# A hybrid encoder layer on eight cores: other sizes for the groups of inner channel blocks in both feed-forward stages

## The chip, the cores and the metric

The kernel runs as one program on the 8 cores of one Trainium2 chip. Each core works on its own share of the requests and no core waits for another. A time is the device time, in microseconds (us), of the slowest core; lower is better. The engines of a core are TensorE (PE in the rows; PEld is its weight load), VectorE (DVE), ScalarE (ACT), GpSimd (POOL) and SyncE (SP). The last two mostly issue the transfers (DMAs) here.

## What is computed

One layer of a streaming encoder, for 2112 rows per core (2048 prompt rows and two times 32 sample rows) of 1024 channels: feed-forward 1, a mixing part (causal convolution and a gated recurrence), attention over 256 memory tokens, feed-forward 2, a last normalization. Only the two feed-forward parts matter here. Their inner width is D_FF = 2816, which is 22 blocks of 128 channels.

```python
def swiglu(x, w_gate, w_up, w_down):
    return (jax.nn.silu(x @ w_gate) * (x @ w_up)) @ w_down

x = x + 0.5 * swiglu(rms_norm(x, w['ffn1_norm']), w['ffn1_w_gate'], w['ffn1_w_up'], w['ffn1_w_down'])
# convolution, recurrence, output projection, attention
x = x + 0.5 * swiglu(rms_norm(x, w['ffn2_norm']), w['ffn2_w_gate'], w['ffn2_w_up'], w['ffn2_w_down'])
```

## The kernel before

**Order of the work.** The stages follow each other: feed-forward 1 (in code stage p = 0, here "stage one"), the convolution stage, the recurrence, attention, feed-forward 2 (p = 1, "stage two"). The whole residual (`xres`) stays in SBUF during a feed-forward stage. Each engine has its own instruction list, and semaphores order them against each other.

**Groups, bands, items.** The 22 inner blocks are cut into six groups. `FG` (line 26) lists for each group its first block and its number of blocks. The 2112 rows are cut into five bands (`FB`, `FT`, lines 27 and 28) of 512, 512, 512, 384 and 192 columns, which are 4, 4, 4, 3 and 2 row tiles; the last tile, number 16, is only 64 high. A pair (group, band) is an item; `ITEMS` (line 297) lists all 30, group by group and in each group band 0 to 4. Items 15 to 19 are group 3, items 20 to 24 group 4, items 25 to 29 group 5. `U` (lines 299 to 302) counts the hidden blocks before an item: each item has as many as its group has blocks. `DN` (lines 300 to 303) counts the down outputs before an item: two for each row tile, whatever the group's size.

**One item on TensorE** (`ffn` in `pe`, from line 799). `gate_up(i)` makes for each block of the group 8 gate matmuls (line 847) into one of the banks ps_ta, ps_tb, and 8 up matmuls (line 864) into one of ps_tc, ps_td. `down(i)` makes for each row tile two outputs of 512 channels (line 896; line 888 for tile 16). An output is a sum over the blocks of the group, so it has as many matmuls as the group has blocks. It goes into one of three banks (ps_te, ps_tf, ps_tg) in turn, and before it TensorE waits until VectorE has emptied that bank (`s_xa`, line 894). The order is gate_up(i+1), down(i), gate_up(i+2), and so on. One `down(i)` is called a down pass here.

**One item on the other engines.** ScalarE makes the silu of each gate bank (line 1426). VectorE multiplies it with the up bank into `hT` (`hidden`, line 1764), and after the last block of item i+1 it adds the down outputs of item i, halved, to `xres` (`residual`, line 1805). So the first addition of a pass stands behind the last hidden product on VectorE. There are as many additions per pass as down outputs.

**Weights** (`ffn_group`, lines 584 to 595, on GpSimd's queue). There are two sets of buffers; group gi uses set gi % 2. Gate and up weights of a group are loaded when the gate and up matmuls of the group two before are done (line 590), the down weights when its down passes are done (line 594). Between these, in stage one, GpSimd's queue also holds other loads, among them the second `kbK` load, which waits for memory step 45 and stands ahead of the loads of group 5.

**Work hung on hidden-block numbers in stage one.** `KVU` (lines 307 to 311) gives for some hidden blocks the steps of the memory projections that TensorE makes beside them, all through one bank that ScalarE has to empty between two steps (`kv_step`, `kv_evict`). Steps 28 to 43 hang on blocks 61 to 68, two on each; steps 44 and 45 on blocks 69 and 70; steps 46 and 47 on blocks 75 and 76. `TOEP` (line 314) hangs two builds of convolution tables on VectorE on each of the items 22 to 29.

Of the kernel before, what the change touches and what calls it, by code (L numbers as in the profile page):

```python
# [22 lines left out]
EPS = 1e-6  # L23
N_CORES = 8

FG = [(0, 4), (4, 4), (8, 4), (12, 2), (14, 4), (18, 4)]
FB = [(0, 512), (512, 512), (1024, 512), (1536, 384), (1920, 192)]
FT = [[0, 1, 2, 3], [4, 5, 6, 7], [8, 9, 10, 11], [12, 13, 14], [15, 16]]
MN = [512, 512, 512, 512, 64]
# [21 lines left out]
def build_nc():  # L51
# [46 lines left out]
    with ExitStack() as st:  # L98
# [197 lines left out]

        ITEMS = [(gi, b) for gi in range(len(FG)) for b in range(5)]
        NI = len(ITEMS)
        U = [0]
        DN = [0]  # L300
        for gi_, b_ in ITEMS:
            U.append(U[-1] + FG[gi_][1])
            DN.append(DN[-1] + 2 * len(FT[b_]))
# [243 lines left out]
        def pool(e):  # L547
# [36 lines left out]
            def ffn_group(p, views, gi):  # L584
                _, wgs, wus, wds = ffn_mem[p][:4]
                wg_v, wu_v, wd_v = views
                f0, gf = FG[gi]
                s = gi % 2
# [165 lines left out]
        def pe(e):  # L754
# [44 lines left out]
            def ffn(p):  # L799
# [28 lines left out]
                def gate_up(i):  # L828
                    gi, b = ITEMS[i]
                    gf = FG[gi][1]  # L830
                    s = gi % 2
# [43 lines left out]
                def down(i):  # L875
                    gi, b = ITEMS[i]
                    gf = FG[gi][1]
                    s = gi % 2
# [482 lines left out]
        def act(e):  # L1361
# [36 lines left out]
            def ffn(p):  # L1398
# [20 lines left out]
                for i, (gi, b) in enumerate(ITEMS):  # L1419
                    n = FB[b][1]  # L1420
                    nxt = FT[b + 1] if gi == 0 and b < 4 else []
                    for fi in range(FG[gi][1]):
                        u = p * UA + U[i] + fi
# [844 lines left out]
```

## Time and profile before

| | us |
|---|---|
| median of 3 runs | 1574.17 |
| lowest and highest of them | 1571.27, 1596.57 |
| the profiled execution, its own time | 1574.87 |
| its span on the slowest core (core 0) | 1573.3 |
| spans of the eight cores | 1560.2 to 1573.3 |
| TensorE busy, of the span | 1470.1 (93%) |
| VectorE busy | 817.1 (52%) |
| ScalarE busy | 550.3 (35%) |

The span runs from the first to the last instruction of a core. A time in a row of the timeline counts from the start of the span. "<-DVE sb_xres L1805" in brackets behind a row says that the engine stood idle for so many microseconds before this row and that VectorE's instruction of that line let it go on. Stage one lies between about 20 and 554 us of the span, stage two between about 1073 and 1560 us.

### The profile page before, as it was taken

The page shows a single profiled execution, that of the slowest core. Times are in us where ns is not written, and L with a number is a line of the kernel's source. Part 1 is how long each engine was busy: PE and PEld are TensorE (multiplying, and loading weights), DVE is VectorE, ACT ScalarE, POOL GpSimd, SP SyncE. Part 2 cuts the span into 40 slices and gives each one's busy share as a digit, 9 for nine tenths or more (in the row PEclk, how much of TensorE's full clock was granted, in tenths as well). Part 3 has the DMA queues.
Part 4 walks back from the last instruction along what each step waited for, and adds up shares of the span by engine and source line. Part 5 has one row for each costly group of instructions (what it writes and reads, how often), then busy time and mean ns, then how long its engine had stood idle before and what let it go on. Part 6 is the DMA issues. An engine that isn't in the chain of part 4 may idle for free.

```text
span 1573.3 us, 26380 instructions; the slowest of 8 cores (1560.2 to 1573.3 us)
## 1 busy us (share of the span) xinstructions
PE 1470.1 (93%) x9046; PEld 771.8 (49%) x9188; DVE 817.1 (52%) x1298; ACT 550.3 (35%) x1067; POOL 196.5 (12%) x315
## 2 busy tenths in 40 slices
PE   4999999999999988896999899998999999999996
PEld 3554554644454545662444444554554545444543
DVE  2554333344355665553677677774543434444457
ACT  3521212222112343266777674665311111111133
POOL 2411001000000021030111212113100000000012
PEclk9999999999999999998999999999999999999999
DMA  9955145683431296343232325665041200450014
GB/s 196 218 81 88 27 76 82 118 141 67 75 47 62 108 181 132 93 138 124 95 115 84 139 108 141 115 95 81 1 68 27 28 14 5 77 81 1 1 57 165
DMA packets 92113, 139.58 MB, mean 89 GB/s; under 512 B 15931, under 2 KB 65979, under 8 KB 90705
## 3 DMA queue, kind: packets, MB, share of 16 engines
q0 software_dynamic: 53488, 56.77, 25.1%
q1 hardware_dynamic: 38497, 81.12, 15.3%
q8 instruction: 77, 1.26, 0.3%
q14 instruction: 51, 0.42, 0.1%
HBM read 155.27 MB, written 37.15 MB: 122 GB/s over the span
## 4 chain that ended last, share of the span: by engine, by line
PE 81%; issue 4%; DVE 4%; ACT 3%; DMA 3%; SPq 2%; POOL 1%; DVEq 0%; ACTq 0%; POOLq 0%
PE ps_ta L847 9%; PE ps_tb L847 9%; PE ps_tc L864 9%; PE ps_td L864 9%; PE ps_tg L896 6%; PE ps_tf L896 6%; PE ps_te L896 6%; PE ps_tT L764 2%; PE ps_tc L1267 2%; SPq L447 1%; PE ps_ta L1047 1%; DMA sb_wu_f<-w1u 1%; PE ps_tc L1061 1%; PE ps_tb L1061 1%; PE ps_tc L1047 1%
## 5 line engine op out<-in xcount | busy, mean ns | idle before, releaser
L1426 ACT ACTIVATE sb_sg_f<-ps_ta 128x512 f32<-128x512 f32 (+2 forms) x110 | 57.4, 522 | 449.8 <-PE ps_ta L847 444.7
L1764 DVE TENSOR_TENSOR sb_hT_f<-sb_sg_f,ps_td 128x512 bf16<-128x512 f32 (+2 forms) x110 | 65.3, 594 | 235.9 <-PE ps_td L864 231.7
L1764 DVE TENSOR_TENSOR sb_hT_f<-sb_sg_f,ps_tc 128x512 bf16<-128x512 f32 (+2 forms) x110 | 65.3, 594 | 220.0 <-PE ps_tc L864 203.0
L864 PE MATMUL ps_tc<-sb_xnT_f,sb_wu_f 128*128 128x512 bf16 (+2 forms) x859 | 171.9, 342 | 1.0 <-DVE sb_hT_f L1764 0.8
L847 PE MATMUL ps_ta<-sb_xnT_f,sb_wg_f 128*128 128x512 bf16 (+2 forms) x847 | 168.9, 340 | 3.1 <-ACT sb_xnT_f L1372 1.4
L847 PE MATMUL ps_tb<-sb_xnT_f,sb_wg_f 128*128 128x512 bf16 (+2 forms) x849 | 170.3, 340 | 0.8
L864 PE MATMUL ps_td<-sb_xnT_f,sb_wu_f 128*128 128x512 bf16 (+2 forms) x849 | 170.1, 340 | 0.8
L1426 ACT ACTIVATE sb_sg_f<-ps_tb 128x512 f32<-128x512 f32 (+2 forms) x110 | 57.3, 521 | 189.8 <-PE ps_tb L847 189.6
L896 PE MATMUL ps_tg<-sb_wd_f,sb_hT_f 128*128 128x512 bf16 x460 | 120.5, 379 | 2.4 <-DVE sb_xres L1805 1.7
L896 PE MATMUL ps_te<-sb_wd_f,sb_hT_f 128*128 128x512 bf16 x459 | 120.2, 379 | 1.2 <-DVE sb_xres L1805 0.7
L896 PE MATMUL ps_tf<-sb_wd_f,sb_hT_f 128*128 128x512 bf16 x459 | 119.9, 379 | 1.4 <-DVE sb_xres L1805 0.5
L847 PEld LDWEIGHTS ps_ta<-sb_xnT_f,sb_wg_f 128*128 128x128 bf16 x864 | 80.9, 98 | 77.1 <-issue 6.9
L864 PEld LDWEIGHTS ps_tc<-sb_xnT_f,sb_wu_f 128*128 128x128 bf16 x864 | 82.3, 98 | 73.2 <-issue 2.6
L864 PEld LDWEIGHTS ps_td<-sb_xnT_f,sb_wu_f 128*128 128x128 bf16 x864 | 81.9, 98 | 70.1
L847 PEld LDWEIGHTS ps_tb<-sb_xnT_f,sb_wg_f 128*128 128x128 bf16 x864 | 81.6, 98 | 69.4
L1728 DVE SCALAR_TENSOR_TENSOR sb_xnb<-sb_xres,sb_rstd,sb_gb 128x1024 bf16<-128x1024 f32 (+1 forms) x68 | 87.1, 1281 | 37.2 <-POOL sb_rstd L567 33.5
L1805 DVE SCALAR_TENSOR_TENSOR sb_xres<-ps_te,sb_xres 128x512 f32<-128x512 f32 (+1 forms) x136 | 93.8, 690 | 23.9 <-PE ps_te L896 11.5
L1805 DVE SCALAR_TENSOR_TENSOR sb_xres<-ps_tf,sb_xres 128x512 f32<-128x512 f32 (+1 forms) x136 | 93.8, 689 | 23.7 <-PE ps_tf L896 12.0
L1805 DVE SCALAR_TENSOR_TENSOR sb_xres<-ps_tg,sb_xres 128x512 f32<-128x512 f32 (+1 forms) x136 | 93.8, 689 | 22.4 <-PE ps_tg L896 11.2
L1367 ACT ACTIVATE sb_sqj<-sb_xres 128x1024 bf16<-128x1024 f32 (+1 forms) x85 | 89.9, 1057 | 35.7 <-DVE sb_xres L1805 23.2
L564 POOL TENSOR_SCALAR sb_ss<-sb_ss 128x1 f32<-128x1 f32 (+1 forms) x85 | 36.1, 425 | 490.0 <-ACT sb_sqj L1367 489.1
L896 PEld LDWEIGHTS ps_tg<-sb_wd_f,sb_hT_f 128*128 128x128 bf16 x472 | 45.2, 98 | 59.0 <-issue 7.8
(325 smaller groups left out, 1954.6 us busy)
## 6 DMA issues: line engine op xcount, KB each, us to landing
sb_xres<-x_in SPq DMA_DIRECT2D x16, 512.0 KB, 10.6
sb_xres<-x1d SPq DMA_DIRECT2D x16, 512.0 KB, 3.3
y_out<-sb_yb SPq DMA_DIRECT2D x16, 512.0 KB, 2.7
x2d<-sb_xres SPq DMA_DIRECT2D x14, 512.0 KB, 2.8
x1d<-sb_xres SPq DMA_DIRECT2D x3, 2048.0 KB, 7.6
sb_wd_f<-w1d POOLq DMA_DIRECT2D x5, 1024.0 KB, 19.3
sb_wd_f<-w2d POOLq DMA_DIRECT2D x5, 1024.0 KB, 8.8
sb_wg_f<-w1g POOLq DMA_DIRECT2D x4, 1024.0 KB, 16.7
```

What stands on the lines that cost most here:

```text
L564: e.tensor_scalar(out=ss[0:rows, t:t + 1], in0=ss[0:rows, t:t + 1], scalar1=EPS, scalar2=None, op0=ALU.add).then_inc(s_ms, 1)
L764: mm = e.transpose(out=BF[:, k * 128:k * 128 + rows], in_=xnb[n % 2][0:rows, k * 128:(k + 1) * 128], identity=idb[0:rows, 0:rows])
L847: mm = e.matmul(pg[u % 2][:, 0:n], lhsT=wgs[s][:, k, fi * 128:(fi + 1) * 128], rhs=xnT[b][:, k, :], start=(k == 0), stop=(k == KC - 1))
L864: mm = e.matmul(pu[u % 2][:, 0:n], lhsT=wus[s][:, k, fi * 128:(fi + 1) * 128], rhs=xnT[b][:, k, :], start=(k == 0), stop=(k == KC - 1))
L896: mm = e.matmul(pd[d % 3][0:rows, :], lhsT=hT[i % 2][:, fi, ti * 128:ti * 128 + rows], rhs=wds[s][:, fi, dh * 512:(dh + 1) * 512], start=( ...
L1047: mm = e.matmul(bank[0:rows, :], lhsT=lhs, rhs=win[part][:, k, :], start=(k == 0), stop=(k == KC - 1))
L1061: mm = e.matmul(bank[:, x * n:(x + 1) * n], lhsT=win[part][:, k, h * 128:(h + 1) * 128], rhs=xg[:, k, 0:n], start=(k == 0), stop=(k == KC ...
L1367: e.activation(out=sqj[0:rows, :], in_=xres[0:rows, t, :], func=AF.Square, scale=1.0 / 32.0, accum_out=ss[0:rows, t:t + 1]).then_inc(s_sq, 1)
L1426: e.activation(out=sg[u % 2][:, 0:n], in_=pg[u % 2][:, 0:n], func=AF.Silu).then_inc(s_sg, 1)
L1728: e.scalar_tensor_tensor(out=xnb[n % 2][0:rows, :], in0=xres[0:rows, t, :], scalar=rstd[0:rows, t:t + 1], in1=gb[0:rows, :], op0=ALU.mult, ...
L1764: e.tensor_tensor(out=hT[i % 2][:, fi, 0:n], in0=sg[u % 2][:, 0:n], in1=pu[u % 2][:, 0:n], op=ALU.mult).then_inc(s_h, 1)
L1805: e.scalar_tensor_tensor(out=xres[0:rows, t, dh * 512:(dh + 1) * 512], in0=part, scalar=0.5, in1=xres[0:rows, t, dh * 512:(dh + 1) * 512], ...
```

## The change

One constant changes. Groups 3 and 4 had two and four blocks and have three each; both stages use the same list. Everything that is derived from it moves along: the sizes of the weight loads of groups 3 and 4, the number of matmuls in a down output of these groups, the hidden-block numbers at which items 16 to 20 begin, and with them the items in which the memory steps of `KVU` fall.

```diff
-FG = [(0, 4), (4, 4), (8, 4), (12, 2), (14, 4), (18, 4)]
+FG = [(0, 4), (4, 4), (8, 4), (12, 3), (15, 3), (18, 4)]
```

## Rows read from the trace of the kernel before

**Rows 1.** The page: span, TensorE's busy time, its granted clock in 40 slices.
```profile
span 1573.3 us, 26380 instructions; the slowest of 8 cores (1560.2 to 1573.3 us)
...
PE 1470.1 (93%) x9046; PEld 771.8 (49%) x9188; DVE 817.1 (52%) x1298; ACT 550.3 (35%) x1067; POOL 196.5 (12%) x315
...
PE   4999999999999988896999899998999999999996
...
PEclk9999999999999999998999999999999999999999
```

**Rows 2.** The page: the chain that ended last, by engine.
```profile
PE 81%; issue 4%; DVE 4%; ACT 3%; DMA 3%; SPq 2%; POOL 1%; DVEq 0%; ACTq 0%; POOLq 0%
```

**Rows 3.** Timeline, TensorE, stage two: start, duration, instruction; four-block pass, then two-block.
```profile
1302.41 1.03 PE L896 MATMUL ps_tf<-sb_wd_f,sb_hT_f 128*128 128x512 bf16 x4
...
1309.32 1.46 PE L847 MATMUL ps_ta<-sb_xnT_f,sb_wg_f 128*128 128x384 bf16 x8
...
1353.71 0.59 PE L896 MATMUL ps_te<-sb_wd_f,sb_hT_f 128*128 128x512 bf16 x2
1354.14 0.59 PE L896 MATMUL ps_tf<-sb_wd_f,sb_hT_f 128*128 128x512 bf16 x2
...
1355.42 0.59 PE L896 MATMUL ps_te<-sb_wd_f,sb_hT_f 128*128 128x512 bf16 x2 [0.25 <-DVE sb_xres L1805]
...
1358.33 1.89 PE L847 MATMUL ps_ta<-sb_xnT_f,sb_wg_f 128*128 128x512 bf16 x8
```

**Rows 4.** Timeline, VectorE, in the same two passes.
```profile
1303.61 0.69 DVE L1805 SCALAR_TENSOR_TENSOR sb_xres<-ps_tf,sb_xres 128x512 f32<-128x512 f32 x1 [0.24 <-PE ps_tf L896]
1304.48 0.69 DVE L1805 SCALAR_TENSOR_TENSOR sb_xres<-ps_tg,sb_xres 128x512 f32<-128x512 f32 x1 [0.17 <-DVE sb_xres L1805]
...
1354.59 0.68 DVE L1805 SCALAR_TENSOR_TENSOR sb_xres<-ps_te,sb_xres 128x512 f32<-128x512 f32 x1
...
1355.88 0.68 DVE L1805 SCALAR_TENSOR_TENSOR sb_xres<-ps_tg,sb_xres 128x512 f32<-128x512 f32 x1
1356.47 0.68 DVE L1805 SCALAR_TENSOR_TENSOR sb_xres<-ps_te,sb_xres 128x512 f32<-128x512 f32 x1
```

**Rows 5.** Stretches, five two-block passes per stage: length, PE busy, clock, DMA share, GB/s.
```profile
338.51:342.94 4.43, 4.25 (x17) 1.00 1.07 212
...
389.18:390.69 1.51, 1.51 (x9) 1.00 0.90 93
sum 18.03, PE 17.34; mean PE 3.47
...
1353.71:1358.33 4.62, 4.26 (x17) 1.00 0.37 69
...
sum 18.33, PE 17.25; mean PE 3.45
```

**Rows 6.** The same view of core 5, one two-block pass of stage two.
```profile
1340.65:1345.27 4.62, 4.26 (x18) 1.00 0.61 108
```

**Rows 7.** Timeline, TensorE, stage one, item 19: a memory step.
```profile
369.71 0.38 PE L795 MATMUL ps_tT<-sb_wh,sb_VTb 128*128 128x512 bf16 x1 [0.43 <-ACT sb_mst L1396]
```

**Rows 8.** Timeline, TensorE, stage one, item 24: third hidden block.
```profile
454.18 0.82 PE L864 MATMUL ps_tc<-sb_xnT_f,sb_wu_f 128*128 128x192 bf16 x8 [0.38 <-DVE sb_hT_f L1764]
```

**Rows 9.** Group 5: load issues, first uses (timeline); landing times of up loads (tile).
```profile
380.55 0.92 POOL L591 DMA_DIRECT2D sb_wg_f<-w1g  x1
...
461.34 1.89 PE L847 MATMUL ps_ta<-sb_xnT_f,sb_wg_f 128*128 128x512 bf16 x8
...
1382.85 0.88 POOL L591 DMA_DIRECT2D sb_wg_f<-w2g  x1 [34.51 <-PE ps_td L864]
...
1469.81 1.89 PE L847 MATMUL ps_ta<-sb_xnT_f,sb_wg_f 128*128 128x512 bf16 x8
...
DMA to landing us min/median/max: 7.3/16.7/30.4
```

## The prediction

> **What bounds the kernel now.** I read the page first. The span is 1573.3 us, TensorE is busy for 1470.1 us of it and its granted clock is at the upper level, 2.4 GHz, in nearly every slice [rows 1]. The chain of work that ended last is 81% TensorE [rows 2]. So only what changes TensorE's work, or what holds it up, can change the time. The count of matmuls does not change: both lists of sizes add up to 22 blocks and keep six groups. What is left is where TensorE stands still, and for that I read the timeline of TensorE around the down passes, then VectorE's timeline of the same microseconds.
>
> A down pass with four blocks starts at 1302.41 and the next gate matmul at 1309.32 [rows 3]: 6.91 us for 8 outputs of 4 matmuls, so 0.216 us a matmul and 0.864 us an output. That is bare matmul time. A pass with two blocks starts at 1353.71 and the next gate matmul at 1358.33: 4.62 us, where 8 x 2 x 0.216 = 3.46 us would do. The reader should see where it stands still: the first three outputs follow each other by 0.43 us, and the fourth starts at 1355.42 in place of 1355.01, "<-DVE sb_xres". An output needs one of three banks (ps_te, ps_tf, ps_tg), and VectorE must have added the bank's old content to the residual first. VectorE starts such an addition every 0.60 us (1355.88, then 1356.47) [rows 4]. With two blocks TensorE makes an output in 0.43 us, VectorE takes one away in 0.60 us, and after three banks VectorE sets the pace. With four blocks it is the other way round: 0.864 us against 0.60 us, and VectorE is the one that waits ("[0.17 <-DVE" stands between its additions) [rows 4].
>
> **The change, part by part.** (1) It removes the two-block group. In stage one its five down passes take 18.03 us, in stage two 18.33 us [rows 5]. The fifth, with one full tile and the half-height tile 16, has no wait in it (1.51 us, all of it busy). The other four hold 3 x 16 + 12 = 60 matmuls, 60 x 0.216 = 12.96 us. What was lost is 18.03 - 1.51 - 12.96 = 3.56 us in stage one and 18.33 - 1.51 - 12.96 = 3.86 us in stage two, together 7.42 us. Core 5, which has the shortest span, loses the same in a pass, 4.62 us [rows 6], so this is not a trait of the slowest core.
>
> (2) It puts two three-block groups where a two-block and a four-block one were. The trace of before has no three-block pass, so I bound it by its neighbours. Steady pace: 3 x 0.216 = 0.648 us an output against VectorE's 0.60 us, so VectorE keeps up, by 0.05 us an output. The start is the tight spot. In the four-block pass VectorE's first addition starts 1303.61 - 1302.41 = 1.20 us after the pass, which is 0.34 us after the first output's 0.864 us of matmuls. With three blocks I take 0.648 + 0.34 = 0.98 us. In the two-block pass the fourth output starts 1355.42 - 1354.59 = 0.83 us after the first addition. So the first bank is free 0.98 + 0.83 = 1.81 us into the pass, and TensorE wants it at 3 x 0.648 = 1.94 us. The margin is 0.13 us. The product of the last hidden block, which stands before the first addition on VectorE, ends at 1354.59 - 1353.71 = 0.88 us, before 0.98 us, so it does not move this. Lower bound of the new cost: 0, as in four-block passes. Upper bound: the two-block loss in each of the 16 long passes (four in each of two groups and two stages), about 16 x 7.42 / 8 = 14.8 us. I take 0: both the pace and the start fall on the four-block side. I keep both ends for the range.
>
> (3) The hidden-block numbers shift, and the memory work of stage one is hung on them (KVU, from hidden block 61 on). Its sixteen steps of two matmuls, 28 to 43, then all fall into 512-wide blocks of bands 0 to 2, where before the last two fell into the 192-wide band 4. There TensorE waited once for ScalarE to empty the shared bank, "[0.43 <-ACT sb_mst" at 369.71 [rows 7]. That wait goes: -0.43 us. The queue of GpSimd loads group 5 after step 45, which is in hidden block 70; this block now lies in group 3, before the group's end, so it no longer delays the load. The Toeplitz builds on VectorE hang on items 22 to 29 and stay there. They cost a wait of 0.38 us at the third block of the 192-wide item 24 [rows 8]. A third block is still there, so I count this wait as unchanged.
>
> (4) Weights. Group 4 is loaded as early as before and used later. Group 5 is loaded when group 3's gate and up matmuls are done, which now comes later. In stage two it is issued at 1382.85 and first used at 1469.81 [rows 9], a cover of 87 us. The new issue is five blocks later (3 x 3.46 + 2.60 + 1.32 = 14.3 us) and has three longer passes before it (15.55 in place of 13.58 us), so at about 1399.1; the use moves up by 3.9 to 1465.9. That leaves 67 us. The longest landing of an up load is 30.4 us [rows 9]. In stage one the issue at 380.55 goes to about 388 and the use at 461.34 to 457, 69 us. Cost 0; if the cover were gone, each microsecond late would be one in the span.
>
> (5) The granted clock has nothing to regain: it is 1.00 in the two-block passes, waits and all [rows 5]. The Trainium skill, "TensorE: Matmul & The Clock Gate", section "A second HAM failure mode: psum-queue depth-cycling", tells that short idle moments between matmul groups that cycle through banks make the clock fall and cost more than themselves. By it the sum would be larger than -7.85 us, by the row it is not, and I follow the row.
>
> Sum: -3.56 - 3.86 - 0.43 = -7.85 us. The profiled execution took 1574.87 us with a span of 1573.3, so 1567.0 us by its own time. It lies 0.7 us above the median of 1574.17 us. From the median the forecast is 1566.3 us, 0.5% less.
>
> **The rivals.** *A, the forecast*, as above: 1566.3 us, itself between 1563 and 1570 us.
>
> *B, three-block passes wait too.* The margin is only 0.13 us: if VectorE's first addition comes more than that later, each of the 16 long passes stalls at the fourth output. At the 0.41 us that the two-block pass loses there, 16 x 0.41 = 6.6 us come back and 1572.9 us is left. At the upper bound of part 2 it is 1574.2 - 7.85 + 14.8 = 1581.1 us. Against it speaks that the pace of 0.648 us would win back 0.05 us an output.
>
> *C, the gain doesn't arrive.* Stage one's 3.99 us could be taken up by a transfer that the next stage waits for anyway; then 1570.3 us. For it: the middle of the kernel is less full of TensorE [rows 1]. Against it: its transfers start on events of stage one and so start earlier.
>
> *D, slower: weights of group 5 late.* Place: the first gate matmul of group 5. It decides from a landing of over 67 us; for over 2% slower it would take 67 + 31 + 8 = 106 us, 3.5 times the longest landing seen. At that point the time is 1574.2 + 31 = 1605 us.
>
> *E, the clock comes back as well.* If on the core that sets the end the 120 matmuls of the eight waiting passes ran at the lower level, 1.2 GHz, they would cost another 120 x 0.216 = 25.9 us, and removing the waits would give 1566.3 - 25.9 = 1540.4 us. Core 0's rows and core 5's show 1.00 there [rows 5, 6], which leaves it next to nothing. It is the case that the section on bank cycling of the page named above would argue for.
>
> **How the numbers follow.** A 0.78, B 0.08, C 0.09, D 0.02, E 0.01, the rest (0.02) is something that I don't see, shared by both signs. The predicted time is A's. The range takes A with its error, C, and B up to its first price, and adds the 1 to 3 us by which undisturbed executions differ (1571.27 to 1574.87 us): 1560 to 1576 us. About 2% is what a measurement of this kernel can tell from no change, and 7.85 us is 0.5%. Faster by over 2% needs E (0.02 with the unseen), slower D or as much (0.02), and 0.96 stay within.
>
> **What would show each step.** Part 1 and 2: in both stages groups 3 and 4 have down passes of about 5.18 us for eight outputs, all TensorE, with no "<-DVE sb_xres" before a down matmul; were B true, such a row stands at the fourth output. Part 3: no wait for ScalarE's sb_mst between the 512-wide blocks of group 3; the Toeplitz wait in item 24 stays. Part 4: no DMA named before the first gate matmul of group 5. The start of the convolution stage should come about 4 us earlier, that of stage two too (if not, C), and the end about 8 us earlier. A new wait in the 192-wide items 19 and 24, where three blocks give VectorE less time than four, would make the prediction wrong in its small terms.

## The result, and the profile after

| | before | changed |
|---|---|---|
| executions that count, us | 1570.28 to 1575.08 | 1564.36, 1567.29 |
| ratio, 95% interval | | 0.9954 (0.9935 to 0.9974) |
| second series of executions, ratio | | 0.9951 (0.9935 to 0.9967) |

The changed kernel is 0.46% faster, 7.2 us of 1573 (4.1 to 10.2); this rests on only two executions of it. The second series, with five, gives 7.7 us (5.2 to 10.2). The forecast was 7.85 us and 1566.3 us. In some executions of either kernel the cores of one or both dies show a lower granted clock and a longer span, so times and ratios here leave such executions out, and rows of the changed kernel come from core 5, whose die was spared in its profile. The view of all cores shows it (span, mean granted clock):

```profile
core 0: 1584.2 us, clock 0.969
...
core 5: 1550.0 us, clock 0.988
```

The timeline of TensorE on core 5, stage two, first and second down pass of group 3 (start, duration, instruction), answers to [rows 3]:

```profile
1341.00 0.81 PE L896 MATMUL ps_te<-sb_wd_f,sb_hT_f 128*128 128x512 bf16 x3
...
1342.29 0.81 PE L896 MATMUL ps_tg<-sb_wd_f,sb_hT_f 128*128 128x512 bf16 x3
1343.07 0.81 PE L896 MATMUL ps_te<-sb_wd_f,sb_hT_f 128*128 128x512 bf16 x3
...
1346.31 1.89 PE L847 MATMUL ps_ta<-sb_xnT_f,sb_wg_f 128*128 128x512 bf16 x8
...
1356.67 0.81 PE L896 MATMUL ps_tg<-sb_wd_f,sb_hT_f 128*128 128x512 bf16 x3
1357.31 0.81 PE L896 MATMUL ps_te<-sb_wd_f,sb_hT_f 128*128 128x512 bf16 x3
...
1361.85 1.46 PE L847 MATMUL ps_tb<-sb_xnT_f,sb_wg_f 128*128 128x384 bf16 x8
```

No row of these passes names VectorE any more. The second pass takes 5.18 us for 24 matmuls, 0.216 us each, bare matmul time. The first takes 5.31 us: its fourth output starts 0.78 us (1343.07 - 1342.29) after the third, not 0.65. That is a short wait which the row doesn't mark as idle, because the recorded 0.81 us of an output is longer than its pace. VectorE's timeline of both, which answers to [rows 4], shows how tight the start is:

```profile
1341.64 0.69 DVE L1764 TENSOR_TENSOR sb_hT_f<-sb_sg_f,ps_td 128x512 bf16<-128x512 f32 x1 [3.14 <-PE ps_td L864]
1342.24 0.68 DVE L1805 SCALAR_TENSOR_TENSOR sb_xres<-ps_te,sb_xres 128x512 f32<-128x512 f32 x1
...
1356.94 0.69 DVE L1764 TENSOR_TENSOR sb_hT_f<-sb_sg_f,ps_tc 128x512 bf16<-128x512 f32 x1 [2.77 <-PE ps_tc L864]
1357.65 0.69 DVE L1805 SCALAR_TENSOR_TENSOR sb_xres<-ps_tg,sb_xres 128x512 f32<-128x512 f32 x1
```

In the second pass the first addition starts 0.98 us in (1357.65 - 1356.67), exactly as worked out. In the first, VectorE took up the hidden product 0.64 us into the pass and not 0.27; what delayed it the profile doesn't tell. The addition started at 1.24 us, 0.26 us later than worked out, twice the margin of 0.13 us, and the pass lost the other 0.13 us. One pass in each stage does this: the first of group 4 in stage one (0.12 us) and the first of group 3 in stage two.

The five passes of group 3 in stage two, by stretches (length, TensorE busy, granted clock, DMA share, GB/s), beside [rows 5]:

```profile
1341.00:1346.31 5.31, 5.31 (x26) 1.00 0.02 5
1356.67:1361.85 5.18, 5.18 (x26) 1.00 0.00 0
...
sum 21.71, PE 21.71; mean PE 4.34
```

All of it counts as busy. The length of stage two (start of the first gate matmul to that of the last matmul of line 896) was 485.3 to 486.1 us over the eight cores before and is 481.6 to 482.9 us: 3.6 us less in the mean, and 3.7 us less in the second series. On core 5, group 3 and 4 of stage one, up to the second item of group 5, took 158.66 us (315.46 to 474.12) and take 154.82 (314.81 to 469.63): 3.84 us less. The page of the second series has this chain:

```profile
PE 82%; DMA 4%; issue 4%; DVE 3%; ACT 3%; SPq 2%; POOL 1%; DVEq 0%; POOLq 0%; ACTq 0%
```

TensorE went from 81% to 82% of the chain and VectorE from 4% to 3% [rows 2]. These are rounded shares of one core each, so they fit the gain and don't prove it.

Two small rows of the changed kernel matter later, both of stage one, timeline of TensorE: core 5 in item 24, and, from the second series, core 3 in group 3:

```profile
449.12 0.82 PE L864 MATMUL ps_td<-sb_xnT_f,sb_wu_f 128*128 128x192 bf16 x8 [0.38 <-DVE sb_hT_f L1764]
```

```profile
344.42 0.59 PE L795 MATMUL ps_tT<-sb_wh,sb_VTb 128*128 128x512 bf16 x2 [0.68 <-ACT sb_mst L1396]
```

The first is the table wait of [rows 8], unchanged. The second is new in kind: a memory step waits for ScalarE by 0.3 to 0.8 us on single cores, where the wait of [rows 7] was to go.

### The profile page after: what moved, and what is told of

The parts are those of the page before. It is cut to its first block, busy times and chain, and to the rows that moved or that the text cites. A ratio compares the mean times of both kernels' runs of the same rounds, so it can differ in the third digit from the quotient of the medians.

```text
span 1588.2 us, 26522 instructions; the slowest of 8 cores (1550.0 to 1588.2 us)
## 1 busy us (share of the span) xinstructions
PE 1500.5 (94%) x9188; PEld 781.9 (49%) x9188; DVE 817.4 (51%) x1298; ACT 550.0 (35%) x1067; POOL 196.0 (12%) x315
## 4 chain that ended last, share of the span: by engine, by line
PE 83%; DMA 4%; issue 3%; DVE 3%; ACT 3%; SPq 2%; POOL 1%; DVEq 0%; POOLq 0%; ACTq 0%
PE ps_ta L847 10%; PE ps_tb L847 10%; PE ps_tc L864 10%; PE ps_td L864 9%; PE ps_tf L896 7%; PE ps_tg L896 7%; PE ps_te L896 6%; PE ps_tT L764 2%; PE ps_ta L1047 2%; PE ps_tc L1267 1%; SPq L447 1%; DMA sb_wg_f<-w1g 1%; PE ps_tb L1061 1%; PE ps_tc L1047 1%; PE ps_tc L1061 1%
## 5 line engine op out<-in xcount | busy, mean ns | idle before, releaser
L847 PE MATMUL ps_ta<-sb_xnT_f,sb_wg_f 128*128 128x512 bf16 (+2 forms) x864 | 176.7, 349 | 1.4 <-ACT sb_xnT_f L1372 1.4
L864 PE MATMUL ps_tc<-sb_xnT_f,sb_wu_f 128*128 128x512 bf16 (+2 forms) x864 | 175.9, 348 | 0.4 <-DVE sb_hT_f L1764 0.4
L864 PE MATMUL ps_td<-sb_xnT_f,sb_wu_f 128*128 128x512 bf16 (+2 forms) x864 | 175.9, 348 | 0.4 <-DVE sb_hT_f L1764 0.4
L847 PE MATMUL ps_tb<-sb_xnT_f,sb_wg_f 128*128 128x512 bf16 (+2 forms) x864 | 175.9, 348 | 0.0
L896 PE MATMUL ps_tg<-sb_wd_f,sb_hT_f 128*128 128x512 bf16 x470 | 125.3, 386 | 1.3 <-DVE sb_xres L1805 1.3
L896 PE MATMUL ps_tf<-sb_wd_f,sb_hT_f 128*128 128x512 bf16 x468 | 125.3, 387 | 0.3
L896 PE MATMUL ps_te<-sb_wd_f,sb_hT_f 128*128 128x512 bf16 x470 | 125.5, 387 | 0.0
```

The costliest lines, as they stand in the source:

```text
L847: mm = e.matmul(pg[u % 2][:, 0:n], lhsT=wgs[s][:, k, fi * 128:(fi + 1) * 128], rhs=xnT[b][:, k, :], start=(k == 0), stop=(k == KC - 1))
L864: mm = e.matmul(pu[u % 2][:, 0:n], lhsT=wus[s][:, k, fi * 128:(fi + 1) * 128], rhs=xnT[b][:, k, :], start=(k == 0), stop=(k == KC - 1))
L896: mm = e.matmul(pd[d % 3][0:rows, :], lhsT=hT[i % 2][:, fi, ti * 128:ti * 128 + rows], rhs=wds[s][:, fi, dh * 512:(dh + 1) * 512], start=( ...
```

## The experiments

The theory: VectorE frees the three down banks more slowly than two-block outputs fill them. The rivals: the memory steps, the place of the short group or its loads, or a cost of short groups on TensorE itself.

**One stage at a time.** The lists of sizes are made per stage:

```diff
 FG = [(0, 4), (4, 4), (8, 4), (12, 2), (14, 4), (18, 4)]
+FG_NEW = [(0, 4), (4, 4), (8, 4), (12, 3), (15, 3), (18, 4)]
+FGP = (FG_NEW, FG)      # s1_only; s2_only: (FG, FG_NEW)
 ...
-                f0, gf = FG[gi]
+                f0, gf = FGP[p][gi]
 ...
```

> The new group sizes (4, 4, 4, 3, 3, 4) in stage one alone; stage two keeps 4, 4, 4, 2, 4, 4. Theory (VectorE frees the three down banks more slowly than two-block outputs need them): stage one has no wait for VectorE in a down pass and its long three-block passes take 5.18 to 5.31 us; stage two keeps passes of 4.4 to 4.6 us for two blocks, of which about 1 us each is waiting. The time falls by 3.6 + 0.4 = 4.0 us, 0.25%. Rival C (the gain of stage one is taken up by a transfer of the middle stages): the stage-one stretch is shorter, but stage two starts no earlier and the time is that of before. Rival: only the memory steps matter, then also about -0.4 us.

> The new group sizes in stage two alone; stage one keeps 4, 4, 4, 2, 4, 4, and with it the places of the memory steps. Theory: -3.9 us, 0.25%, all from the four waiting passes of stage two (18.33 us of passes in group 3 before). If the gain came from the memory steps or from the stage-one weight queue: no change here.

Ratios: 0.9969 (0.9921 to 1.0017) and 0.9961 (0.9904 to 1.0018). By themselves they settle nothing, both intervals hold 1. The stretches do. Core 5, a pass of stage one and one of stage two, of the kernel with stage one changed:

```profile
346.09:351.27 5.18, 5.18 (x25) 1.00 0.09 28
1348.37:1352.90 4.53, 4.26 (x18) 1.00 0.00 0
```

and, on core 1, of the kernel with stage two changed:

```profile
338.41:342.84 4.43, 4.26 (x17) 1.00 1.10 228
1370.29:1375.46 5.17, 5.17 (x25) 1.00 0.00 0
```

Each stage follows its own sizes. Stage two is 485.3 to 486.2 us long in the first kernel and 481.5 to 482.5 us in the second, 3.9 us less than before in the mean, so its gain needs nothing from stage one. And with stage one changed, the convolution stage starts at 546.9 to 552.8 us in place of 550.4 to 555.8. The stages between the two feed-forward stages take 507 to 520 us from core to core in either kernel, so a gain of 4 us that arrives can't be read from one core there; the ratio of the whole change, 7 us, says that it does, since the gain of stage two alone would be 3.9 us, below either interval.

**Faster additions, same group.** Half of the residual update of group 3 is left out; everything on TensorE and every transfer stays.

```diff
+                            nw = 256 if gi == 3 else 512
-                            ... out=xres[0:rows, t, dh * 512:(dh + 1) * 512], in0=part, ...
+                            ... out=xres[0:rows, t, dh * 512:dh * 512 + nw], in0=part[:, 0:nw], ...
```

> The old sizes with the two-block group, but in that group VectorE adds only 256 of the 512 columns of each down output (half of the residual update of group 3 is left out, so the result isn't the layer's). TensorE's work and all transfers are those of before. Theory: an addition takes about 0.33 us, less than the 0.43 us of a two-block output, so the waits go although the group still has two blocks: long passes of 3.46 to 3.6 us in place of 4.43 to 4.62, together about -7 us (0.45%). Rival (short groups cost something of their own on TensorE: weight loads, bank switches, fewer matmuls in a sum): the passes stay at 4.4 to 4.6 us and the time is that of before.

Ratio 0.9960 (0.9906 to 1.0014). VectorE's additions and two-block passes on core 5:

```profile
337.17 0.42 DVE L1806 SCALAR_TENSOR_TENSOR sb_xres<-ps_tf,sb_xres 128x256 f32<-128x256 f32 x1
337.60 0.42 DVE L1806 SCALAR_TENSOR_TENSOR sb_xres<-ps_tg,sb_xres 128x256 f32<-128x256 f32 x1
```

```profile
335.97:339.51 3.54, 3.54 (x17) 1.00 0.86 191
1341.69:1345.58 3.89, 3.79 (x17) 1.00 0.67 126
1352.48:1356.12 3.64, 3.64 (x17) 1.00 0.00 0
```

An addition takes 0.43 us (337.60 - 337.17), not the expected 0.33, just the pace of a two-block output, and the long passes fall from 4.43 to 4.62 us to 3.54 to 3.89 us. The eight waiting passes of both stages are 6.3 us shorter on this core, and stage two is 3.2 us shorter in the mean. Above bare matmul time (3.46 us) 0.08 us is left in most of them and 0.43 us in the first of stage two. So of the 1.0 to 1.2 us that a long two-block pass lost, little can be a cost of short groups on TensorE itself: that rival, with passes of 4.4 to 4.6 us, is out.

**A fourth bank.** In stage two, from group 1 on, the down outputs use the idle transpose bank as well; the waits of TensorE and the reads of VectorE are fitted to it.

```diff
+        def dbank(p, d):
+            k = d - p * XA - DN[5]
+            return [B0, B5, B6, B7][k % 4] if p == 1 and k >= 0 else pd[d % 3]
 ...
```

> The old sizes, but in stage two from group 1 on the down outputs rotate through four banks in place of three (the bank of the transposes is idle there). VectorE is as slow as before. Theory: the fifth output is the first that needs a bank again, VectorE still starts an addition each 0.60 us, so the end of an 8-output two-block pass is set by the eighth output at 1.71 + 3 x 0.60 = 3.51 us plus 0.43 us: 3.94 us in place of 4.43 to 4.62, a loss of about 0.5 us in place of 1.0 to 1.2; the 6-output pass takes about 2.75 us in place of 3.24. Stage two gains about 2.2 us, stage one nothing. Rival (the loss is not the wait for a bank): passes as before.

Ratio 0.9992 (0.9930 to 1.0053). The four passes in stage two on core 2:

```profile
1345.26:1349.28 4.02, 3.94 (x17) 1.00 0.78 130
1356.19:1360.12 3.93, 3.92 (x18) 1.00 0.00 0
1365.32:1369.15 3.83, 3.82 (x17) 1.00 0.00 0
1371.79:1374.42 2.63, 2.63 (x14) 1.00 0.09 5
```

14.41 us for what took 16.82 us [rows 5, without the fifth pass], 2.4 us less where 2.2 was expected. More banks put the wait off and do not cure the pace. But stage two as a whole is 481.5 to 482.5 us long, 3.7 us less than before, as short as with the new sizes. The rest, 1.3 us, went in group 5, which has four blocks and waits too: there VectorE also makes parts of the final normalization, 1.28 us each, between the hidden products, and comes late to the additions. TensorE on core 2, item 29, before and with four banks:

```profile
1550.98 1.02 PE L896 MATMUL ps_tg<-sb_wd_f,sb_hT_f 128*128 128x512 bf16 x4 [1.31 <-DVE sb_xres L1805]
```

```profile
1543.74 1.02 PE L903 MATMUL ps_tT<-sb_wd_f,sb_hT_f 128*128 128x512 bf16 x4 [0.44 <-DVE sb_xres L1812]
```

The wait of 1.3 us stands on all eight cores before and is left by the new sizes; the fourth bank takes two thirds of it. With its wide interval the whole time can't show a gain of 2 to 4 us.

**Slower additions in three-block groups.** One small instruction is put behind each addition of groups 3 and 4 in stage two.

```diff
+                            if p == 1 and gi in (3, 4):
+                                n_ = d - XA - DN[15]
+                                e.tensor_reduce(out=yb[0][:, n_:n_ + 1], in_=idf[:], axis=AX.X, op=ALU.max)
```

> The changed kernel, with one small extra instruction of VectorE (a maximum over 128 columns into a spare column, never read) behind each addition of groups 3 and 4 in stage two. Taken as 0.2 us, the pace is 0.60 + 0.2 = 0.80 us against the 0.648 us of a three-block output. Theory (the three-block pass is free of waits only because VectorE is just faster): the waits for VectorE come back in the three-block passes of stage two, from the fifth output on; an 8-output pass takes about 5.66 us in place of 5.18 to 5.31, a 6-output pass 4.06 in place of 3.89, together about +3.2 us. Rival (three-block passes have much slack): passes stay at 5.2 us. The four-block passes are not touched and stay at 6.91 us.

Ratio 0.9980 (0.9969 to 0.9991), 3.1 us faster than before (1.4 to 4.9), so about 4 of the 7 us are given back; the interval holds the expected 3.2 as well. VectorE's timeline and three passes, core 5:

```profile
1368.53 0.68 DVE L1805 SCALAR_TENSOR_TENSOR sb_xres<-ps_te,sb_xres 128x512 f32<-128x512 f32 x1
1369.13 0.28 DVE L1809 TENSOR_REDUCE sb_yb<-sb_idf 128x1 f32<-128x128 f32 x1
1369.32 0.68 DVE L1805 SCALAR_TENSOR_TENSOR sb_xres<-ps_tf,sb_xres 128x512 f32<-128x512 f32 x1
```

```profile
1350.52:1356.39 5.87, 5.87 (x26) 1.00 0.02 4
1366.74:1372.38 5.64, 5.64 (x26) 1.00 0.00 0
1389.77:1393.82 4.05, 4.05 (x21) 1.00 0.37 43
```

The pace is 0.79 us and the passes are those expected, to 0.02 us but for the first. Stage two is 484.7 to 485.5 us long, 3.1 us more in the mean than in the changed kernel. Note that TensorE counts as all busy here: the recorded 0.81 us of a three-matmul output covers a gap of up to 0.16 us. The length of a pass shows the wait; the busy time doesn't.

**Another place for the short group.**

```diff
-FG = [(0, 4), (4, 4), (8, 4), (12, 2), (14, 4), (18, 4)]
+FG = [(0, 4), (4, 4), (8, 4), (12, 4), (16, 2), (18, 4)]
```

> The old sizes in another order: 4, 4, 4, 4, 2, 4, so the two-block group comes one place later and group 5 is loaded during a four-block group. Theory: each two-block pass waits as before wherever it stands, stage two loses the same 3.9 us (long passes 4.4 to 4.6 us); in stage one the convolution tables now fall into two-block items, and in item 24 (two blocks of 192 columns) VectorE is later still, which costs 1 to 2 us more. Time that of before, plus 0 to 2 us. Rival (the place of the short group, its loads and the memory steps made the cost): several us of the change's gain appear here too.

Ratio 1.0031 (1.0018 to 1.0044): 4.9 us slower, more than expected. The two-block passes behave as said, 4.43 to 4.53 us in stage two, whose length is that of before (485.2 to 486.0 us), and the table builds cost 0.65 us in one pass of stage one. The rest stands elsewhere. Timeline of TensorE on core 5:

```profile
295.09 1.01 PE L789 MATMUL ps_tT<-sb_KTb,sb_wh 128*128 128x256 bf16 x4 [4.62 <-ACT sb_mst L1396]
...
464.83 0.59 PE L896 MATMUL ps_tf<-sb_wd_f,sb_hT_f 128*128 128x512 bf16 x2 [0.80 <-DVE sb_xres L1805]
```

A memory step waits 4.6 us, on all eight cores 2.6 to 4.9 us, and ScalarE's timeline says why:

```profile
294.26 0.58 ACT L1396 CAST sb_mst<-ps_tT 128x512 bf16<-128x512 f32 x1 [6.10 <-DMA md<-sb_mst]
```

SyncE's stores of the memory products (from ScalarE's staging tiles `mst` to `md`, and in the later steps to `vwd`) are late while the weights of group 3, now four blocks, land. The transfers of 262 to 305 us on core 5 (KB each, median us to landing), of the kernel before and then of this one:

```profile
md<-sb_mst SPq DMA_DIRECT2D x13, 128.0 KB, 4.4
...
sb_wu_f<-w1u POOLq DMA_DIRECT2D x1, 512.0 KB, 10.6
```

```profile
md<-sb_mst SPq DMA_DIRECT2D x12, 128.0 KB, 7.3
...
sb_wu_f<-w1u POOLq DMA_DIRECT2D x1, 1024.0 KB, 21.8
```

Over the eight cores the median of the md stores is 4.2 to 5.8 us before and 6.2 to 8.3 us here.

**The same order, with the weights earlier.** To tell the load from the order, only the place of the load in GpSimd's queue changes.

```diff
                 wh_load(k)
+                if k == 3:
+                    ffn_group(0, v1, 3)
 ...
             e.dma_start(out=kbK[:], in_=ck_in[0]. ...
-            ffn_group(0, v1, 3)
```

> The order 4, 4, 4, 4, 2, 4 again, in which TensorE stood still for 4.6 us in stage one before the sixth memory step of group 2 while the four-block weights of group 3 (3 MB) were landing. Here the queue of GpSimd issues these weights about 60 us earlier, behind the fourth load of memory projection weights, so that they have landed before the first of the md stores. Theory (the weight load slows SyncE's 128 KB stores, these keep ScalarE's three staging tiles, ScalarE keeps the shared bank, and TensorE waits): the wait for sb_mst before a memory step shrinks from 4.6 us to 0.2 us, the convolution stage starts 4 to 5 us earlier than in that order kernel, and the time is about that of before plus 0.7 us. Rival (the order of the blocks or the memory steps themselves cost it): the wait of several us stays.

Its one execution that counts took 1574.25 us beside 1573.48 to 1577.79 us of the kernel before. The waits of TensorE from 200 to 330 us on core 5 (total, times, longest):

```profile
PE ps_tT L790 <- ACT sb_mst L1397: 0.7, 3, 0.2
```

No core waits more than 0.2 us there, the md stores land in 2.1 to 2.6 us, and the convolution stage starts at 551.7 to 558.1 us in place of 556.9 to 563.1. The load made the wait, the order didn't.

**The memory steps alone.**

```diff
-(28, range(61, 69), 2)
+(28, range(60, 68), 2)
```

> The old sizes, with the memory steps 28 to 43 hung on hidden blocks 60 to 67 in place of 61 to 68, so that none of them is in the 192-wide item 19. Theory: TensorE's wait for ScalarE's sb_mst in item 19 (0.2 to 0.4 us) goes, and nothing else changes: at most -0.4 us, the down passes of group 3 still wait for VectorE. If the memory steps were the larger part of the change, the stretch of group 3 in stage one would be shorter by more than 1 us.

One execution, 1577.95 us, beside 1570.85 to 1577.54 us of the kernel before. No gain shows, and the passes of group 3 are as before. The wait in item 19 is gone, but four of the eight cores have a wait of 1.2 to 1.7 us at another memory step, as core 0, group 3, where ScalarE in turn waited for stores to `vwd`:

```profile
ACT sb_mst L1396 <- DMA vwd<-sb_mst: 6.9, 3, 3.4
...
PE ps_tT L795 <- ACT sb_mst L1396: 1.6, 1, 1.6
```

**Table builds moved, in the changed kernel.**

```diff
-        TOEP = {i_: [2 * (i_ - 22), 2 * (i_ - 22) + 1] for i_ in range(22, 30)}
+        TOEP = {i_: [2 * n_, 2 * n_ + 1] for n_, i_ in enumerate((20, 21, 23, 24, 25, 26, 28, 29))}
```

> The changed kernel, with the builds of the convolution tables moved from items 22 to 29 to items 20, 21, 23 to 26, 28 and 29, so that none stands before the hidden products of the 192-wide items 24 and 29. Theory: the two waits of TensorE for VectorE's hidden product in items 24 and 29 of stage one (0.54 us each, start to start) go, no other appears: 1 us less than the changed kernel, so about 9 us (0.55%) less than before. If the builds at item 20 or 21 have to wait for the memory steps, VectorE is late there and stage one is longer than in the changed kernel.

Ratio 0.9950 (0.9933 to 0.9968). On core 5 the wait in item 24 is gone, and from the first pass of group 3 to the convolution stage it is 202.2 us (342.37 to 544.6) in place of 203.2 (342.66 to 545.9). Both kernels were timed once more, on one chip:

> The changed kernel itself once more, beside the two others of this call. By the waits that went away, -7.85 us against before, 0.5%; stage two from its first gate matmul to its last down matmul 3.8 us shorter.

> The changed kernel with the convolution tables built in items 20, 21, 23 to 26, 28 and 29, once more, now on the same chip as the changed kernel. Theory: 1 us less than the changed kernel, all of it in items 24 and 29 of stage one, which is less than these timings can tell; the stretch of stage one shows it.

Ratios 0.9951 (0.9935 to 0.9967) and 0.9946 (0.9932 to 0.9961); 1 us can't be told by them. But the new profile of the changed kernel held a surprise on its slowest core, core 5. Timeline of TensorE:

```profile
303.15 0.60 PE L789 MATMUL ps_tT<-sb_KTb,sb_wh 128*128 128x256 bf16 x4 [3.49 <-ACT sb_mst L1396]
```

It is the wait of the order kernel. With the old sizes and the old order, 1 of 40 cores in five profiles waited more than 0.2 us at steps 12 to 27 (2.1 us). With three-block weights it is 7 of 48 cores in six profiles, by 0.8 to 4.1 us.

**Both cures in the changed kernel:** the tables as above, and the load of group 3 moved as in the order kernel.

> The changed kernel with both cures: the convolution tables built in items 20, 21, 23 to 26, 28 and 29, and the weights of group 3 in stage one issued behind the fourth load of memory projection weights, about 60 us earlier. Theory (the three-block weights of group 3, landing beside SyncE's md stores, cost some cores up to 4.1 us before a memory step, and the slowest core sets the time): no core waits more than 0.2 us for sb_mst in the memory steps 12 to 27, the two waits for the hidden product in items 24 and 29 are gone, and the time is 1 to 3 us less than the changed kernel's, 0.55 to 0.7% less than before. Rival (the early load collides with something else, such as the memory projection weights or the mk and mv stores): a new wait of TensorE between 210 and 270 us, and no gain or a loss.

Ratio 0.9948 (0.9911 to 0.9985). No core waits more than 0.2 us at steps 12 to 27 or at a hidden product, none has a new wait between 210 and 270 us, and the slowest span is 1560.2 us, where the second profile of the changed kernel has 1568.4; that is one profile of each. It is faster than the kernel before. The expected 1 to 3 us over the changed kernel the intervals don't show: by the ratios it is about 0.5 us.

## Why the prediction held, point by point

*What bounds the kernel* and *the removed waits (part 1)*: right. 3.86 us were to go from stage two; 3.6 and 3.7 went in the two profiles of the changed kernel and 3.9 with stage two changed alone. The fall of the waits with faster additions, their partial fall with a fourth bank and their return with slower additions show that it is the rate of bank clearing, from either side. What I left out is that group 5 waits as well, for 1.3 us at the end of stage two. The change doesn't touch it, so the forecast loses nothing by it.

*Three-block passes (part 2)*: right in pace and, in most passes, in the 0.98 us to the first addition. Taken as 0, it cost 0.12 to 0.13 us in one pass of each stage. Rival B was there in small: the margin of 0.13 us was as thin as said. It didn't spread: the passes behind it take 5.18 us.

*Memory steps (part 3)*: half right, and its working was too short. The wait in the 192-wide item 19 went, and the table wait in item 24 stayed, as did a like one in item 29 that I had not named. The 0.43 us of [rows 7] is read too high. The row says x1 where the step has two matmuls, so the record of the first is missing and its 0.216 us sits in the idle time. Its neighbours, TensorE on core 0:

```profile
368.45 0.82 PE L864 MATMUL ps_tc<-sb_xnT_f,sb_wu_f 128*128 128x192 bf16 x8
...
369.92 0.82 PE L847 MATMUL ps_tb<-sb_xnT_f,sb_wg_f 128*128 128x192 bf16 x8
```

From start to start that is 1.47 us for a group of eight 192-wide matmuls (0.66) and a step (0.43), so the wait is worth 0.38 us. Most cores show it as 0.2 us of idle time. On core 5, stage one then adds up: 3.56 + 0.38 - 0.12 = 3.82 us, and 3.84 were measured. But I counted only how wide the blocks are, and not that steps closer together also store more often. With the new sizes, single cores wait 0.3 to 0.8 us at steps 28 to 43, core 3 above because ScalarE waits 2.9 us for a store of vwd, and up to 1.7 us in the kernel with the steps shifted. That the closer steps cause it is argued from the code and not tried by itself. The -0.43 us are an average at best.

*Weights (part 4)*: "Cost 0" is the step that failed. I asked whether the weights of groups 4 and 5 arrive in time, and they do. I did not ask what the larger load of group 3 does to others while it lands. Its gate, up and down weights grow from 512 to 768 KB each, beside the md stores: 3.5 us on core 5 in one of two profiles, nothing on any core in the other. As the slowest core sets the time, this can take back part of the gain. Whether it did stays open: the first series gained 7.2 us and the second, in whose profile the wait stands, 7.7, and both intervals hold 7.85.

*Clock (part 5)*: the granted clock is 1.00 in the passes after, as in [rows 5] before. Case E had nothing to give back.

*C* (1570.3 us, a gain of 3.9) lies outside both intervals, 4.1 to 10.2 and 5.2 to 10.2 us, so the gain of stage one arrived. The sign named for it is rougher: stage two starts 4.2 us earlier in the mean of cores 4 to 7 in the first profile (1064.0 and 1059.8 us), but only about 0.5 us earlier in the mean of all eight in the second (1066.2 and 1065.7), where cores alone differ by over 10 us. *D* did not come: no DMA is named before the first gate matmul of group 5.

## What to carry to other kernels

Where one engine fills banks and another clears them, compare the two rates per output, and not the busy shares: VectorE was busy 52% of the span and still held TensorE up, because outputs of two matmuls come every 0.43 us and leave every 0.60 us. Cut an accumulation so that each output's matmuls last longer than clearing it. An extra bank puts the wait off and leaves the pace, but it also helps where the clearing engine is late because of other work: here a fourth bank alone shortened stage two by 3.7 us, as much as the new sizes. The two together were not tried. When a group grows, look at what its larger transfer lands beside, not only at whether it is in time.

## What was not expected of the hardware

A weight load on one queue holds up TensorE through four links: it slows 128 KB stores of another queue (median landing, core by core, 4.2 to 5.8 us beside 512 KB loads of group 3, 5.1 to 7.0 us beside 768 KB loads, 6.2 to 8.3 us beside 1024 KB loads, and 2.1 to 2.6 us where the load came earlier), these keep ScalarE's staging tiles, ScalarE keeps the shared bank, TensorE waits. The effect on TensorE rises steeply with size: a wait over 0.2 us on one core in 40 at 512 KB, on 7 in 48 at 768 KB, on all eight at 1024 KB. The first two counts differ by little more than chance could make; the third doesn't. And adding 256 columns in place of 512 takes 0.43 us from start to start in place of 0.60: halving the width saved 0.17 us, not half.
